# A decoder step on eight cores: the first norm applied after the first three up tiles, both means begun from four tiles, and another order for the first weights

## The chip, the cores and the metric

The program runs on the 8 cores of one Trainium2 chip, each core with its own 128 tokens and its own decode token, without traffic between them. The metric is the device time of the slowest core in microseconds (us), the median of several runs. A difference between two kernels is judged by runs of both on the same chip.

## The reference, cut to what matters

One layer of a hybrid decoder. The part after the two branches is where most of the change lies:

```python
mixed = sigmoid(g_ssm) * ssm_out + sigmoid(g_attn) * attn_out
x = layer_norm(ALPHA * x + mixed @ w_out, ln1_g, ln1_b)     # norm 1 of 2
hid = square(relu(x @ w_up))                                # 1024 -> 4096
x = layer_norm(ALPHA * x + hid @ w_down, ln2_g, ln2_b)      # norm 2 of 2

def layer_norm(x, g, b):
    mu = mean(x); var = mean(square(x - mu))
    return (x - mu) * rsqrt(var + LN_EPS) * g + b
```

All is float32. Ahead of it stand the input projection (of all tokens for B, K, V and the 16 x tiles, of a core's own 129 columns for the rest), a Mamba-2 scan and a stick-breaking attention.

## The kernel before, in words

The kernel is written engine by engine in raw instructions; semaphores set all order, and each engine runs its own list from the top. TensorE (PE) is the engine that the rest is built around. A **unit** is one 1024x128 weight tile (512 KB): units are numbered in the order in which PE uses them (`U_DT`, `U_B` four, `U_Q` eight, `U_K` two, `U_V`, `U_C`, then 16 slots of a z and an x tile, then gates, branches, `U_OUT`, `U_UP`, `U_DOWN`). The DMA queue of SyncE (SP) loads them in that same order into a ring of 5 tiles, and from the gates on of 15 (`MORE` further ones in the tile named `late`); a load waits in its queue until the tile that it replaces was used, and every later load waits behind it. The tile of `U_DT`, `U_B` and `U_B + 1` are loaded by ScalarE's own queue (L833 to L842).

Units that see all tokens (B, K, V, x) run in three passes of split fp32: ScalarE (ACT) rounds a tile to fp32r (`wh`), VectorE (DVE) subtracts to get the rest (`wl`), and PE does hi*hi, hi*lo, lo*hi (L387 to L389). The input x is split in the same way, tile by tile of 128 channels (`split_x`), as it lands. At the start PE goes through the eight x tiles k: the dt product of tile k (L439), unit B0 of tile k-1, unit B1 of tile k-3. The four zero matmuls after dt of tiles 0 and 1 (L448) keep PE busy.

From the output projection on all is small: 129 columns per core, features on the partitions, 8 tiles of 128x129 for the 1024 features (`res`). A unit there is 8 matmuls (16 records in the trace), each 128x128 weights with 129 columns. Output tile o goes to PSUM bank o % 5; the PE may start tile o once tile o-5 was evacuated. DVE adds the residual as each tile ends (`res = ALPHA * x + PSUM`, L1394, L1420), GpSimd (POOL) adds up tiles 0 to 5 (L1540), and when the last tile is there:

- PE: the column sums of the POOL sum and of tiles 6 and 7 by a matmul with ones (`mean`, L753, L756)
- DVE: the mean (L1398), then `res - mean` in five pieces (L1401); ACT: their squares (L785); PE: the column sums of the eight squares (`variance`, L763), and in the first norm eight matmuls whose results nobody reads (L773)
- ACT: square root; DVE: reciprocal (L1404), then tile by tile the product (L1413), and scale and shift by g and b, four tiles on ACT, four on DVE (L1409)
- first norm: the up units follow, whose first one waits tile by tile for the normed `res`; ACT does the relu, POOL the square. Second norm: SP sends y out in four pairs of tiles.

## Time and profile before

| | |
|---|---|
| median of 3 runs | 703.25 us (703.08 to 704.74) |
| the profiled execution's own time | 703.96 us, 1.86 us more than its span |
| span of its slowest core (3) | 702.1 us |
| spans of the eight cores | 694.0 to 702.1 us |
| busy on core 3: PE, DVE, ACT, POOL | 98%, 46%, 46%, 28% |
| granted TensorE clock, mean of a core | 0.955 to 0.966 |

The span runs from the first to the last instruction of a core; the traced execution took 0.7 us more than the median. A granted clock of 1.00 is 2.4 GHz, 0.50 is 1.2 GHz; this kernel also shows long stretches at 0.81. "Idle before, releaser" behind a row is the time in which the engine stood still before it, and whose end it waited for. The profile shows 8 cores; where no core is named, the rows are core 3's.

### The profile page before, as it was taken

The page shows a single profiled execution, that of the slowest core. Times are in us where ns is not written, and L with a number is a line of the kernel's source. Part 1 is how long each engine was busy: PE and PEld are TensorE (multiplying, and loading weights), DVE is VectorE, ACT ScalarE, POOL GpSimd, SP SyncE. Part 2 cuts the span into 40 slices and gives each one's busy share as a digit, 9 for nine tenths or more (in the row PEclk, how much of TensorE's full clock was granted, in tenths as well). Part 3 has the DMA queues.
Part 4 walks back from the last instruction along what each step waited for, and adds up shares of the span by engine and source line. Part 5 has one row for each costly group of instructions (what it writes and reads, how often), then busy time and mean ns, then how long its engine had stood idle before and what let it go on. Part 6 is the DMA issues. An engine that isn't in the chain of part 4 may idle for free.

```text
span 702.1 us, 12867 instructions; the slowest of 8 cores (694.0 to 702.1 us)
## 1 busy us (share of the span) xinstructions
PE 687.3 (98%) x5330; PEld 663.4 (94%) x5330; DVE 325.9 (46%) x528; ACT 325.4 (46%) x531; POOL 199.2 (28%) x309
## 2 busy tenths in 40 slices
PE   8999999999999999999999999999999999999994
PEld 7899989999999999999999999999999999999994
DVE  3456432065777777787887777740110220000003
ACT  3364422145878887887777787751100021110002
POOL 0035114340334444354445443531000111110000
PEclk9999899999999999999999999988988898889998
DMA  9662834172111222222222211399997757889910
GB/s 240 198 178 75 242 89 120 46 187 83 42 66 63 79 79 80 78 74 81 79 80 80 57 52 59 114 305 346 266 276 247 249 163 251 241 247 274 293 39 31
DMA packets 36121, 102.65 MB, mean 146 GB/s; under 512 B 4928, under 2 KB 12512, under 8 KB 36064
## 3 DMA queue, kind: packets, MB, share of 16 engines
q1 hardware_dynamic: 28912, 93.29, 43.8%
q0 software_dynamic: 2112, 5.27, 2.6%
q10 hardware_dynamic: 5040, 3.28, 1.6%
q8 instruction: 42, 0.69, 0.4%
q14 instruction: 15, 0.12, 0.1%
HBM read 98.83 MB, written 2.99 MB: 145 GB/s over the span
## 4 chain that ended last, share of the span: by engine, by line
PE 93%; DVE 2%; ACT 2%; DMA 2%; issue 0%; ACTq 0%
PE PS L717 32%; PE PS L387 13%; PE PS L388 12%; PE PS L389 12%; PE PS L416 7%; PE PS L422 5%; PE PS L648 4%; PE PS L615 2%; PE PS L632 2%; DMA ring<-w 2%; ACT work L785 1%; PE PS L763 1%; PE PS L537 1%; PE PS L593 1%; PE PS L595 1%; PE PS L439 0%
## 5 line engine op out<-in xcount | busy, mean ns | idle before, releaser
L387 PE MATMUL PS<-xh,wh 128*128 128x342 f32 x552 | 182.5, 331 | 1.4 <-DVE wl L1087 1.1
L388 PE MATMUL PS<-xl,wh 128*128 128x342 f32 x552 | 176.5, 320 | 0.0
L389 PE MATMUL PS<-xh,wl 128*128 128x342 f32 x552 | 175.9, 319 | 0.0
L785 ACT ACTIVATE work<-work 128x1024 f32<-128x1024 f32 (+4 forms) x83 | 75.2, 914 | 139.7 <-DVE work L1401 117.5
L387 PEld LDWEIGHTS PS<-xh,wh 128*128 128x128 f32 x552 | 104.2, 189 | 5.5 <-issue 3.3
L388 PEld LDWEIGHTS PS<-xl,wh 128*128 128x128 f32 x552 | 104.3, 189 | 0.0
L389 PEld LDWEIGHTS PS<-xh,wl 128*128 128x128 f32 x552 | 104.1, 189 | 0.0
L1105 DVE SCALAR_TENSOR_TENSOR xs<-raw,convp_sb,xs 128x1028 f32<-128x1028 f32 x60 | 82.6, 1376 | 2.7 <-ACT xs L785 1.0
L1420 DVE SCALAR_TENSOR_TENSOR work<-work,PS 128x129 f32<-128x129 f32 x8 | 2.3, 290 | 121.1 <-PE PS L717 121.1
L416 PE MATMUL PS<-xo,ring 128*128 128x129 f32 (+1 forms) x448 | 55.8, 282 | 0.0
L416 PEld LDWEIGHTS PS<-xo,ring 128*128 128x128 f32 x448 | 53.8, 197 | 0.4 <-issue 0.4
L717 PE MATMUL PS<-work,late 128*128 128x129 f32 x400 | 53.0, 302 | 0.6 <-ACT work L785 0.6
L717 PEld LDWEIGHTS PS<-work,late 128*128 128x128 f32 x400 | 52.4, 217 | 0.9 <-issue 0.8
L785 ACT ACTIVATE late<-PS 128x129 f32<-128x129 f32 x48 | 13.1, 279 | 80.2 <-PE PS L717 80.2
L717 PE MATMUL PS<-late 128*128 128x129 f32 x352 | 40.3, 276 | 0.0
L717 PEld LDWEIGHTS PS<-late 128*128 128x128 f32 x352 | 40.1, 193 | 0.0
L1087 DVE TENSOR_TENSOR wl<-ring,wh 128x1024 fp32r<-128x1024 f32 x23 | 28.0, 1215 | 14.9 <-ACT wh L793 14.9
L717 PE MATMUL PS<-work,ring 128*128 128x129 f32 x240 | 32.5, 308 | 0.0
L717 PEld LDWEIGHTS PS<-work,ring 128*128 128x128 f32 x240 | 32.3, 223 | 0.0
L648 PE MATMUL PS<-work,btok 128*128 128x128 f32 x256 | 31.5, 277 | 0.0
L1545 POOL TENSOR_TENSOR late<-late 128x129 f32<-128x129 f32 x32 | 12.8, 401 | 65.4 <-ACT late L785 65.4
L1526 POOL DMA_DIRECT2D hl<-hlast x16 | 10.1, 630 | 75.1 <-DVE hlast L1328 75.1
(214 smaller groups left out, 1145.8 us busy)
## 6 DMA issues: line engine op xcount, KB each, us to landing
ring<-w SPq DMA_DIRECT2D x90, 512.0 KB, 5.6
late<-w SPq DMA_DIRECT2D x72, 512.0 KB, 5.3
work<-x SPq DMA_DIRECT2D x4, 513.0 KB, 11.0
big<-x SPq DMA_DIRECT2D x4, 513.0 KB, 16.8
big<-cum_scr SPq DMA_DIRECT2D x16, 128.0 KB, 4.1
ring<-w ACTq DMA_DIRECT2D x2, 512.0 KB, 10.1
kT_v<-h ACTq DMA_DIRECT2D x16, 64.0 KB, 3.9
hl<-hlast POOLq DMA_DIRECT2D x16, 64.0 KB, 4.6
```

Of the source, the lines that this page charges most:

```text
L387: mm(out, w_hi, hi, start=start, stop=False)
L388: mm(out, w_hi, lo, start=False, stop=False)
L389: return mm(out, w_lo, hi, start=False, stop=stop)
L416: op = mm(out, w[:, k, :], xo[:, k, 4 - before:CW], start=(k == 0), stop=(k == KT - 1))
L422: op = tr(PS[:, b0 + c // 4, 128 * (c % 4):128 * (c % 4) + 128], src[:, 128 * c:128 * c + 128], ident)
L615: op = mm(PS[64 * k:64 * k + 64, 7, 128:256], vtok[:, HALF * half + kb, 64 * kv:64 * kv + 64], wts[:, 512 * k + 128 * kb:512 * k + 128 * k ...
L632: op = mm(PS[:, 3 + k, :], qsplit[rows, a, :], ksplit[rows, b, keys], start=(i == 0), stop=(i == 2))
L648: op = mm(SIN if c < NCH - 1 else SOWN, btok[:, c, 128 * g:128 * g + 128], xw[:, 128 * c:128 * c + 128], start=(c in (0, NCH - 1)), stop=( ...
L717: op = mm(PS[:, o % OBANKS, 0:W], w[:, k, :], src[:, i, :], start=(i == 0), stop=(i == KT * len(us) - 1))
L785: return nc.scalar.activation(out, in_, f, **kw)
L1087: tt(lo, tile_at(u), hi.bitcast(F32), ALU.subtract).then_inc(s_wl, 1)
L1105: stt(xs[:, :], raw[:, k:k + ACCLEN], convp[:, ct, k:k + 1], xs[:, :], ALU.mult, ALU.add).then_inc(s_conv, 1)
```

## The change

Four things are changed.

1. **The mean in two steps.** `sums` takes a first mean from tiles 0 to 3 alone, while out tile 4 is still fresh (one more matmul with ones between the out units 4 and 5). DVE centres tiles 0 to 4 by it at once, and tiles 5 to 7 are built as `ALPHA * x - first mean` ahead of time, so that one addition of PSUM is left. The tiles thus hold values centred by an estimate, and the squares are taken from them. When the last tile is there, PE sums what is left of the mean and the squares (POOL has added up six tiles and their squares), and the variance is `mean(square) - mean^2`. The remaining mean is then taken off by DVE (tiles 0, 1) and POOL (2 to 7). Both norms have this. Scale and shift now are done by ACT for six tiles, by DVE for two.
2. **The first three up units run on data not yet normed.** ACT writes `scaled = g * res` (centred by the first mean only) and next to it two columns, g and b. A unit over these 131 columns gives W'(g*res), W'g and W'b; DVE and ACT apply mean, reciprocal of the deviation and shift afterwards (`finish_scaled`: copy of two columns, two operations of 128x129, then the relu). The eight matmuls without a reader are gone. The units from the fourth on read the normed `res` as before.
3. **The first weights.** `U_B` is loaded in two pieces (2 and 6 of its 8 k tiles) and split in two; `U_B + 1` is issued right behind instead of after the split of x tile 0; the zero matmuls after dt of tile 1 are gone.
4. **K earlier.** The first K tile is loaded ahead of the eight Q tiles (`LOADS`) and split by ACT after `first_tap(2)`, by DVE after `conv(2)`, instead of after Q tile 5 and after `keep_b(3)`. The second K tile is split after Q tile 6 instead of 7. The fifth Q tile's load now waits for the K split.

```diff
+LOADS = ([n for n in range(U_Q)] + [U_K] + [n for n in range(U_Q, U_K)] + [n for n in range(U_K + 1, N_UNIT)])
...
+FIRST = 4
+FOLD = 3
+ADDED = 12
+CENTRE = ((0, 2), (2, 4), (4, 5))
+BY_VECTOR = (2, 5)
+BY_SCALAR = tuple(n for n in range(KT) if n not in BY_VECTOR)
...
-                    if k < 2:
+                    if k == 0:
                         zeros(BRIDGE)
                 for n in range(2):
                     lag = 1 + 2 * n
-                    if k == lag:
-                        pe.wait_ge(s_wl, n + 1)
+                    if n == 0 and k == lag:
+                        pe.wait_ge(s_wl, 1)
+                    if k == lag + (FIRST_W if n == 0 else 0):
+                        pe.wait_ge(s_wl, split_done(U_B + n))
...
+            def sums(l, o, n):
+
+                total, squares = PS[:, 6, 256:256 + W], PS[:, 7, 0:W]
+                if n == FIRST:
+                    pe.wait_ge(s_acc, ADDED * l + 3)
+                    if l:
+                        pe.wait_ge(s_rstd, 5)
+                    mm(PS[:, 6, 0:W], ones, racc, start=True, stop=True).then_inc(s_mean, 1)
+                if n == KT - 1:
+                    pe.wait_ge(s_acc, ADDED * l + 4)
+                    mm(total, ones, racc, start=True, stop=False)
+                    pe.wait_ge(*evacuated(o + n - 1))
+                    mm(total, ones, res[:, n - 1, :], start=False, stop=False)
                     pe.wait_ge(*evacuated(o + n))
-                    op = mm(PS[:, 6, 0:W], ones, res[:, n, :], start=False, stop=(n == KT - 1))
-                op.then_inc(s_mean, 1)
-
-            def variance(l):
-                for c, (lo, hi) in enumerate(CENTRE):
-                    pe.wait_ge(s_sqs, len(CENTRE) * l + c + 1)
-                    for n in range(lo, hi):
-                        op = mm(PS[:, 7, 0:W], ones, sqs[:, n, :], start=(n == 0), stop=(n == KT - 1))
-                op.then_inc(s_var, 1)
+                    mm(total, ones, res[:, n, :], start=False, stop=True).then_inc(s_mean, 1)
+                    pe.wait_ge(s_acc, ADDED * l + 9)
+                    mm(squares, ones, sqs[:, 0, :], start=True, stop=False)
+                    pe.wait_ge(s_sqs, 6 * l + 6)
+                    for m in (n - 1, n):
+                        op = mm(squares, ones, sqs[:, m, :], start=False, stop=(m == n))
+                    op.then_inc(s_var, 1)
...
-            mean(0, O_OUT)
-            variance(0)
-            for n in range(KT):
-
-                mm(PS[:, 5, 0:W], ones, sqs[:, n, :], start=True, stop=True)
-            for n in range(UPT):
-                out_units(O_UP + n, [U_UP + n], res, (lambda i: normed(0, i)) if n == 0 else None)
+                sums(0, O_OUT, n)
+
+            def unit_of_scaled(n):
+
+                pe.wait_ge(*evacuated(O_UP + n - OBANKS))
+                w = weights(U_UP + n)
+                for k in range(KT):
+                    if n == 0:
+                        pe.wait_ge(s_scaled, k + 2)
+                    op = mm(PS[:, (O_UP + n) % OBANKS, 0:W + 2], w[:, k, :], scaled[:, k, :], start=(k == 0), stop=(k == KT - 1))
+                op.then_inc(s_unit, 1)
+
+            for n in range(FOLD):
+                unit_of_scaled(n)
+            for n in range(FOLD, UPT):
+                out_units(O_UP + n, [U_UP + n], res, (lambda i: normed(0, i)) if n == FOLD else None)
...
-            load(U_B)
+            act.dma_start(first[:, 0:cut_at], w_in[U_B - 1, :, 0:cut_at]).then_inc(s_first, 16)
+            act.dma_start(first[:, cut_at:], w_in[U_B - 1, :, cut_at:]).then_inc(s_w[place[U_B]], 16)
+            load(U_B + 1)
...
+            split_first()
             for k in range(KT):
                 split_x(k)
-                if k == 0:
-                    load(U_B + 1)
-                if k in (0, 2):
-                    split_w(U_B + k // 2)
+                if k == 1:
+                    split_rest()
+                if k == 2:
+                    split_w(U_B + 1)
...
+            def norm_tail(l, o):
                 for c, (lo, hi) in enumerate(CENTRE):
-                    act.wait_ge(s_ctr, len(CENTRE) * l + c + 1)
+                    act.wait_ge(s_ctr, 7 * l + c + 1)
                     fn(sqs[:, lo:hi, :], res[:, lo:hi, :], ACT.Square).then_inc(s_sqs, 1)
-                act.wait_ge(s_var, l + 1)
-                fn(nrm[:, 2, :], PS[:, 7, 0:W], ACT.Sqrt, bias=small[:, 0:1], scale=1.0 / D).then_inc(s_std, 1)
-                for n in range(0, KT, 2):
+                if l == 0:
+                    nc.scalar.copy(scaled[:, :, W:W + 2], lnp[:, 0:2, :].rearrange("p a n -> p n a")).then_inc(s_scaled, 1)
+                for n, before in ((KT - 3, (0, 1, 2, 3)), (KT - 2, (4, 5, 6)), (KT - 1, (7,))):
+                    act.wait_ge(*evacuated(o + n))
+                    fn(sqs[:, n, :], res[:, n, :], ACT.Square).then_inc(s_sqs, 1)
+                    if l == 0:
+                        for m in before:
+                            fn(scaled[:, m, 0:W], res[:, m, :], ACT.Copy, scale=lnp[:, 0, m:m + 1]).then_inc(s_scaled, 1)
+                act.wait_ge(s_rstd, 5 * l + 4)
+                fn(nrm[:, 2, :], nrm[:, 2, :], ACT.Sqrt, bias=small[:, 0:1]).then_inc(s_std, 1)
+                for n in BY_SCALAR:
                     act.wait_ge(s_nd, KT * l + n + 1)
                     g, b = lnp[:, 2 * l, n:n + 1], lnp[:, 2 * l + 1, n:n + 1]
...
+            for n in range(FOLD):
+                act.wait_ge(s_folded, 3 * n + 3)
+                fn(hid[:, n, :], hid[:, n, :], ACT.Relu, bias=fold_cols[:, 2 * n + 1:2 * n + 2], scale=-1.0).then_inc(s_uev, 1)
...
+            def residual(l, x, out, done):
+                for n in range(FIRST + 1):
+                    stt(res[:, n, :], x(n), ALPHA, out(n), ALU.mult, ALU.add).then_inc(done, 1)
+                dve.wait_ge(s_mean, 2 * l + 1)
+                ts(nrm[:, 0, :], PS[:, 6, 0:W], 1.0 / (128 * FIRST), None, ALU.mult).then_inc(s_rstd, 1)
+                dve.wait_ge(s_rstd, 5 * l + 1)
+                dve.wait_ge(*evacuated((O_DOWN if l else O_OUT) + FIRST))
                 for lo, hi in CENTRE:
                     tt(res[:, lo:hi, :], res[:, lo:hi, :], nrm[:, 0:1, :].to_broadcast([128, hi - lo, W]),
                        ALU.subtract).then_inc(s_ctr, 1)
+                for n in range(FIRST + 1, KT):
+                    stt(res[:, n, :], x(n), ALPHA, nrm[:, 0, :], ALU.mult, ALU.subtract).then_inc(s_ctr, 1)
+                for n in range(FIRST + 1, KT):
+                    dve.wait_ge(s_ctr, 7 * l + n - 1)
+                    tt(res[:, n, :], res[:, n, :], out(n), ALU.add).then_inc(done, 1)
+            def norm(l):
+                dve.wait_ge(s_mean, 2 * l + 2)
+                ts(nrm[:, 0, :], PS[:, 6, 256:256 + W], 1.0 / D, None, ALU.mult).then_inc(s_rstd, 1)
+                dve.wait_ge(s_rstd, 5 * l + 2)
+                tt(nrm[:, 1, :], nrm[:, 0, :], nrm[:, 0, :], ALU.mult).then_inc(s_rstd, 1)
+                dve.wait_ge(s_rstd, 5 * l + 3)
+                dve.wait_ge(s_var, l + 1)
+                stt(nrm[:, 2, :], PS[:, 7, 0:W], 1.0 / D, nrm[:, 1, :], ALU.mult, ALU.subtract).then_inc(s_rstd, 1)
+                if l == 0:
+                    dve.wait_ge(s_scaled, 3)
+                tt(res[:, 0:2, :], res[:, 0:2, :], nrm[:, 0:1, :].to_broadcast([128, 2, W]), ALU.subtract).then_inc(s_ctr, 1)
                 dve.wait_ge(s_std, l + 1)
                 v.reciprocal(nrm[:, 3, :], nrm[:, 2, :]).then_inc(s_rstd, 1)
-                dve.wait_ge(s_rstd, 2 * l + 2)
-                dve.wait_ge(s_sqs, len(CENTRE) * (l + 1))
+                dve.wait_ge(s_rstd, 5 * l + 5)
+                dve.wait_ge(s_ctr, 7 * l + 7)
...
+            def finish_scaled(n):
+                dve.wait_ge(s_unit, U_UP + n + 1)
+                col = fold_cols[:, 2 * n:2 * n + 2]
+                at = PS[:, (O_UP + n) % OBANKS, :]
+                copy(col, at[:, W:W + 2]).then_inc(s_folded, 1)
+                dve.wait_ge(s_folded, 3 * n + 1)
+                stt(hid[:, n, :], nrm[:, 0, :], col[:, 0:1], at[:, 0:W], ALU.mult, ALU.subtract).then_inc(s_folded, 1)
+                dve.wait_ge(s_folded, 3 * n + 2)
+                tt(hid[:, n, :], hid[:, n, :], nrm[:, 3, :], ALU.mult).then_inc(s_folded, 1)
...
+            def add_rest(l, o):
+                pool.wait_ge(s_mean, 2 * l + 1)
+                pool.wait_ge(s_ctr, 7 * l + 3)
+                pool.wait_ge(*evacuated(o + FIRST + 1))
+                tt(racc, res[:, FIRST, :], res[:, FIRST + 1, :], ALU.add).then_inc(s_acc, 1)
+                for m in range(1, FIRST + 2):
+                    pool.wait_ge(s_sqs, 6 * l + (m // 2 + 1 if m <= FIRST else m - 1))
+                    if m > 1:
+                        pool.wait_ge(s_acc, ADDED * l + 3 + m)
+                    tt(sqs[:, 0, :], sqs[:, 0, :], sqs[:, m, :], ALU.add).then_inc(s_acc, 1)
+            def centre(l):
+                pool.wait_ge(s_rstd, 5 * l + 2)
+                for lo in (2, 4, 6):
+                    if l == 0:
+                        pool.wait_ge(s_scaled, lo + 3)
+                    if lo == 6:
+                        pool.wait_ge(s_sqs, 6 * l + 6)
+                    tt(res[:, lo:lo + 2, :], res[:, lo:lo + 2, :], nrm[:, 0:1, :].to_broadcast([128, 2, W]),
+                       ALU.subtract).then_inc(s_acc, 1)
             add_up(0, O_OUT)
```

Where the order of instructions matters, the lists read as follows ("waits" names the semaphores that a row waits for).

PE at the first norm, before: the last out unit (L717), then `mean` (L753, L756), `variance` (L763), the eight without a reader (L773) and the first up unit, which waits for each normed tile (s_ln).

```order
L717 MATMUL PS<-work,late 128x129 [waits s_w5,s_bev]
L717 MATMUL PS<-work,late 128x129 x7
L753 MATMUL PS<-xown,cst_sb 128x129 [waits s_acc]
L756 MATMUL PS<-work,cst_sb 128x129 [waits s_bev] x2
L763 MATMUL PS<-work,cst_sb 128x129 [waits s_sqs] x3
L763 MATMUL PS<-work,cst_sb 128x129
L773 MATMUL PS<-work,cst_sb 128x129 x8
L717 MATMUL PS<-work,late 128x129 [waits s_ln_even,s_w6,s_bev]
```

The same place in the changed kernel: L742 is the last out unit, L785 to L789 the mean, L791 and L794 the squares, L809 the first two up units on `scaled` (the tile `hT_v`).

```order
L742 MATMUL PS<-work,late 128x129 [waits s_w5,s_bev]
L742 MATMUL PS<-work,late 128x129 x7
L785 MATMUL PS<-xown,cst_sb 128x129 [waits s_acc]
L787 MATMUL PS<-work,cst_sb 128x129 [waits s_bev]
L789 MATMUL PS<-work,cst_sb 128x129 [waits s_bev]
L791 MATMUL PS<-late,cst_sb 128x129 [waits s_acc]
L794 MATMUL PS<-late,cst_sb 128x129 [waits s_sqs]
L794 MATMUL PS<-late,cst_sb 128x129
L809 MATMUL PS<-hT_v,late 128x131 [waits s_scaled,s_w6,s_bev]
L809 MATMUL PS<-hT_v,late 128x131 [waits s_scaled] x7
L809 MATMUL PS<-hT_v,late 128x131 [waits s_w7,s_bev]
```

Between the last out unit and the first up unit stand 6 matmuls instead of 19, and the up unit no longer waits for normed tiles.

ACT at the start in the changed kernel: the loads of the dt weights, of `U_B` in two pieces and of `U_B + 1` stand ahead of all work, and the first piece's split ahead of x tile 0.

```order
L877 DMA ring<-wdt 128x256
L878 DMA ring<-w 128x256
L879 DMA ring<-w 128x768
L873 DMA ring<-w 128x1024
L885 ACT_TABLE_LOAD
L885 CAST wh<-ring 128x256 [waits s_first]
L836 CAST xh<-work 128x1026 [waits s_x0]
L836 CAST xh<-work 128x1026 [waits s_x1]
L890 CAST wh<-ring 128x768 [waits s_w1]
```

Before, the list was dt weights, `U_B` whole, x tile 0, the load of `U_B + 1`, the split of `U_B`, x tile 1: one load has moved ahead of the first wait, and the larger part of `U_B`'s split behind x tile 1.

## Rows read from the trace of the kernel before

**Rows 1.** The page: busy time of PE, share of the span, instructions.

```profile
PE 687.3 (98%) x5330; PEld 663.4 (94%) x5330; DVE 325.9 (46%) x528; ACT 325.4 (46%) x531; POOL 199.2 (28%) x309
```

**Rows 2.** Span and mean granted clock of three cores.

```profile
core 2: 701.9 us, clock 0.955
core 3: 702.1 us, clock 0.956
core 6: 701.6 us, clock 0.958
```

**Rows 3.** The chain that ended last, first norm: start, us, what.

```profile
557.92 0.27 PE PS L753 x2
...
558.89 0.30 DVE work L1398
...
562.65 0.97 DVE work L1404
...
564.62 1.47 PE PS L717 x10
```

**Rows 4.** Stretches of core 3: PE, PEld, DVE, ACT, POOL busy, clock, DMA share, GB/s.

```profile
550.00:557.00 7.00, 7.00 (x55) 7.00 (x54) 0.87 (x3) 0.00 (x0) 1.11 (x3) 0.81 0.75 256
561.00:573.00 12.00, 11.38 (x98) 11.11 (x98) 3.79 (x13) 3.56 (x10) 1.39 (x4) 1.00 0.29 108
580.00:600.00 20.00, 20.00 (x153) 20.00 (x152) 0.00 (x0) 2.57 (x10) 3.61 (x9) 0.81 0.80 245
635.00:685.00 50.00, 50.00 (x450) 50.00 (x449) 2.03 (x7) 0.00 (x0) 2.15 (x5) 1.00 0.64 195
```

**Rows 5.** The same view of core 6.

```profile
24.00:28.00 4.00, 4.00 (x21) 2.81 (x21) 4.00 (x5) 2.74 (x4) 0.00 (x0) 0.57 0.97 305
580.00:620.00 40.00, 40.00 (x317) 40.00 (x317) 0.00 (x0) 5.30 (x20) 8.05 (x20) 0.86 0.82 256
```

**Rows 6.** Timeline of the second norm, DVE: start, us, what.

```profile
689.61 0.29 DVE L1420 SCALAR_TENSOR_TENSOR work<-work,PS 128x129 f32<-128x129 f32 x1 [6.86 <-PE PS L717]
...
690.48 0.29 DVE L1398 TENSOR_SCALAR work<-PS 128x129 f32<-128x129 f32 x1 [0.58 <-PE PS L756]
...
694.19 0.96 DVE L1404 RECIPROCAL work<-work 128x129 f32<-128x129 f32 x1 [1.87 <-ACT work L785]
...
697.71 0.35 DVE L1409 TENSOR_SCALAR work<-work,colp_sb 128x129 f32<-128x129 f32 x1
```

**Rows 7.** Groups by shape: busy, mean ns | idle before.

```profile
L1481 POOL TENSOR_TENSOR big<-big,cown 128x256 f32<-128x256 f32 x16 | 26.8, 1675 | 1.4
L1540 POOL TENSOR_TENSOR xown<-xown,work 128x129 f32<-128x129 f32 x8 | 3.5, 433 | 33.7 <-DVE work L1420 26.9 <-DVE work L1394 6.8
```

**Rows 8.** Timeline of the start, core 3.

```profile
14.32 0.43 PE L387 MATMUL PS<-xh,wh 128*128 128x342 f32 x1 [1.07 <-DVE wl L1087]
...
16.98 1.23 DVE L1087 TENSOR_TENSOR wl<-ring,wh 128x1024 fp32r<-128x1024 f32 x1 [0.44 <-ACT wh L793]
...
21.70 0.64 PE L439 MATMUL PS<-big,ring 128*32 128x258 f32 x8
```

**Rows 9.** ACT on cores 2 and 6, split of the second B tile.

```profile
17.00 1.04 ACT L793 CAST wh<-ring 128x1024 fp32r<-128x1024 f32 x1 [2.69 <-DMA ring<-w]
20.74 1.04 ACT L793 CAST wh<-ring 128x1024 fp32r<-128x1024 f32 x1 [5.13 <-DMA ring<-w]
```

**Rows 10.** Transfers of the first 30 us, core 3.

```profile
DMA packets 2766, 7.61 MB, mean 254 GB/s; under 512 B 703, under 2 KB 975, under 8 KB 2765
```

**Rows 11.** PE's one wait between 37 and 150 us.

```profile
PE PS L537 <- DVE dec L1179: 0.3, 1, 0.3
```

**Rows 12.** Timeline of the Q units: the second conv on DVE, PE from the fourth Q tile.

```profile
59.61 3.94 DVE L1105 SCALAR_TENSOR_TENSOR xs<-raw,convp_sb,xs 128x1028 f32<-128x1028 f32 x3
72.68 6.67 PE L416 MATMUL PS<-xo,ring 128*128 128x129 f32 x48
```

**Rows 13.** The page: loads of weight tiles, us to landing.

```profile
ring<-w SPq DMA_DIRECT2D x90, 512.0 KB, 5.6
```

112 lines of the change are left out of this document (67 added, 45 removed).

## The prediction

> **What bounds the kernel now.** The page comes first: PE is busy for 98% of the span [rows 1], every other engine for under half. So the end moves only by what changes in PE's list, in PE's few waits, in PE's clock, or behind PE's last matmul. The view of all cores comes second, since the slowest one counts: cores 2, 3 and 6 lie within 0.5 us of each other, at low clocks [rows 2]. What helps only one of them does not help the kernel. Third, the chain shows where PE stands still. From 557.92, the end of the last out unit, to 564.62, the start of the first up unit, there are 6.70 us in which PE has only small matmuls to do and otherwise follows DVE, ACT and DVE again [rows 3]. The second norm has the same shape without any PE work behind it: from 689.61, the last tile's evacuation, to 698.06, the end of the last scale and shift [rows 6]. Fourth, the stretches of core 3 show a granted clock of 0.81 in the out and up units and 1.00 in the down units; in between, around the first norm, it is 1.00 from 561 to 573, where DMA too is at 0.29 instead of 0.75 and more [rows 4]. That rest is part of what the change touches.
>
> **The first norm.** The profiled execution took 703.96 us and its span was 702.1; I sum against 703.96 and take off 0.7 at the end, because the median is 703.25. All times here are core 3's. A matmul with ones costs 0.27 at clock 0.81, two records [rows 3]. What stands on the path after the change:
> - the extra matmul between out units 4 and 5: +0.27, so the last out unit ends at 558.19. It waits for POOL's sum of tiles 0 to 3, ready one out unit earlier (POOL 0.43 per tile, [rows 7]), so no wait.
> - the last tile's evacuation, 0.04 to start and 0.29 as in [rows 6]: 558.52; the mean's last matmul 0.07 later, to 558.86.
> - three matmuls for the squares: 0.81, to 559.67. Their operands: ACT's square of tile 7, 0.32 from 558.54, done in time; POOL's six additions at 0.43 and a little, some 3 us from the evacuation of tile 5, which ends two out units (4.3 us) earlier. DVE's centring work, about 2 us, fits in the same units.
> - the first up unit can start at 559.67; its eighth matmul needs ACT's last scaled tile at about 559.2. No wait.
>
> So PE resumes at 559.67 instead of 564.62: **-4.95**. The price behind it: three units with 131 for 129 columns, 2.2 us each at this clock, +0.10. The norm itself now runs beside these three units, 6.5 us: DVE's reciprocal ends near 561.6, eight products and two scale-shifts take the 2.9 us they take now [rows 6], the normed tiles are there by about 564.5 to 565.5, and up unit 3 begins at 566.2. DVE's `finish_scaled`, some 1 us per unit, then ends by 568.5; PE needs the first of these banks for up unit 5, at 570.5. With the clock at 1.00 both margins shrink by about 1 us and remain. Should they be gone, each microsecond counts fully.
>
> **The clock at the first norm.** At present core 3 works from 564.62 to about 573 at 1.00, then returns to 0.81 [rows 3, 4]. With PE and the loads hardly pausing, I do not see what should bring the rest about: core 3 had 0.81 before the norm, in the up units, and 1.00 only around the pause and in the down units, which begin after the up units' end. Without the rest, those 8.7 us of work last 8.7 / 0.81, **+2.0**. The bounds are 0 (the rest comes anyway) and 2.0. Core 6 has a mean of 0.86 across the up units [rows 5] and changes between the levels on its own; it would lose less. The Trainium skill, TensorE: Matmul & The Clock Gate, section Seeing it yourself, tells of a peak-current limiter that takes the cores of a die to 13/16 of the clock (0.81) in dense work and holds it while the load lasts. By that rule the rest goes; the 1.00 of the down units in [rows 4] does not agree with it, since PE is as dense there.
>
> **The second norm.** After the evacuation at 689.61 the mean stands at the same distance, 0.87 [rows 6]. Three DVE operations of 0.33 (mean, its square, variance) lead to 691.47; the squares' matmuls, six records of 0.11, end within that. Square root 0.4, so the reciprocal starts at 691.9 instead of 694.19. The last eight products and the scale-shifts keep their 2.9 us: DVE has two fewer, ACT two more. The extra matmul earlier costs 0.22 at clock 1.00. Together **-2.1**. POOL now takes the rest of the mean off six tiles, in three operations of 258 columns; no such one is in the trace. Twice the 129 columns of [rows 7] is 0.87 each, done at 693.4, before DVE wants tile 6 at 694.5. The 128x256 operation of [rows 7], run beside a busy DVE, took 1.675; three of those end at 695.8 and would give back 1.0. I take the former, as it is the same place in the program, and DVE has a reciprocal and pauses there. In the Trainium skill, SBUF — State Buffer, section Who interferes with whom, a DVE instruction with two SBUF inputs contends with a reading GpSimd instruction: the products are such, which speaks for part of the 1.0.
>
> **K earlier.** PE's one wait between 37 and 150 us is 0.3, for DVE, which was late with the second K tile's split [rows 11]. Both splits move forward: **-0.3**. The fifth Q tile's load now stands behind the K split on SP's queue, and all later loads behind it. That split is ready once `conv(2)` is over at 63.55 [rows 12], at about 64.9; landing takes 5.6 [rows 13], so 70.5. PE comes to this tile at 72.68 + 2.2 = 74.9 [rows 12]. The margin is 4.4 us; the loads behind it wait for PE's Q units as before.
>
> **The start.** On core 3 the first B matmul waits for its split until 14.32, and the second tile's low part is ready at 18.21 [rows 8]. A first piece of a quarter lands earlier, so B0 of tile 0 can follow dt of tile 1 at about 12.3, 2.0 sooner. But dt of tile 4 at 21.70 also needs B1's first step, and that one needs the second tile's split. On cores 2 and 6 this tile came only at 17.00 and 20.74 [rows 9], and there all that PE does sooner ends in a longer wait. It is issued some 5 us sooner now, behind `U_B` in the same queue, at the cost of the x tiles beside it: 512 KB at 254 GB/s [rows 10] is 2.0 us for one or the other. Gain between 0 and 2.0, I take **-1.0** for cores 2 and 3. The loss side: core 6's clock fell to 0.57 on average from 24 to 28 [rows 5], after PE had waited for that tile. Longer waits on cores 2 and 3 could bring the same there: 4 us at 0.57 lose 1.7.
>
> **Sum.** -4.95 + 0.10 + 2.0 - 2.1 - 0.3 - 1.0 = -6.25. On core 2 the terms are the same within 0.2; core 6 loses less of the clock and ends sooner. 703.96 - 6.25 - 0.7 = **697.0 us**.
>
> **The rivals.**
> - *The rest of the clock comes anyway.* For it: on core 6 the clock changed without a pause; the squares' matmuls are light. Against: [rows 4]. The time is 697.0 - 2.0 = 695.0. Chance 0.24.
> - *The start gives nothing or loses.* The second tile lands no earlier and the x tiles later, PE waits longer and the clock falls to 1.2 GHz for a while. +1.0 to +2.7: 698.0 to 699.7. For it: [rows 9], and DMA is the scarce thing there. Chance 0.14.
> - *POOL or DVE is late in a norm.* POOL at 1.675 costs 1.0 in the second norm; late normed tiles before up unit 3 cost up to 1 more: 698.0 to 699.0. Chance 0.10.
> - *The low clock stays on through the down units.* They take 57.7 us before 689.6, nearly all at 1.00 [rows 4]. If the pause at the norm is what frees them, they would run at 0.81: 57.7 x 0.23 = +13.3, time 710. It outweighs the gains from 27 us of down units at 0.81 on. Against: the clock went back to 0.81 after the pause and rose again only with the down units, so it seems to hang on them. Chance 0.04.
> - *The change does not do what it says*, since a unit or norm waits for something unseen: within 0.3% of before. Chance 0.03.
>
> The forecast itself, 696.0 to 698.0, has 0.45. The range 694.0 to 699.8 leaves out about 2 in 10: the last two rivals, and a start or a clock better than I allow. About 0.3% (2.1 us) is what a measurement of this kernel tells from no change; faster by more 0.93, within 0.03, slower 0.04.
>
> **What would show it.** The first up matmul of core 3 follows the last out matmul by 1.5 us instead of 6.7; no row between them waits over 0.4. The stretch from there on shows 0.81 on cores 2 and 3; 1.00 would speak for the first rival. The second reciprocal starts 2.3 us after the last evacuation instead of 4.6. The wait for `dec` is gone, and no Q unit waits for a load. The eighth dt product comes about 1 us sooner on cores 2 and 3. The prediction is wrong if a slow core is made slow by something here costed at nothing: PE ahead of up units 3 or 5, or the x tiles.

## The result, and the profile after

The changed kernel takes 695.91 us (median of 6 runs, 695.04 to 711.81) and the kernel before 703.61 us beside it: a ratio of 0.9888, 95% interval 0.9874 to 0.9903, or 7.7 us less. The forecast was 697.0, its own range 696.0 to 698.0, the wide one 694.0 to 699.8. The 711.81 is an execution in which one die's cores ran at a lower clock; such executions are left out of every ratio in this document, while a median holds all of a kernel's executions. The profiled execution took 694.35 us.

The page's line of busy times and the spans, to be set against [rows 1, 2]:

```profile
PE 681.5 (98%) x5290; PEld 658.4 (95%) x5290; DVE 330.2 (48%) x544; ACT 330.0 (48%) x547; POOL 206.7 (30%) x323
```

```profile
core 2: 691.9 us, clock 0.956
core 3: 692.6 us, clock 0.958
...
core 6: 691.6 us, clock 0.960
```

PE has 40 records fewer and is still at 98%. Core 3 is the slowest again, and the three cores end 9.5 to 10.0 us earlier, at nearly the same mean clocks.

The first norm in the chain of core 3 (start, us, what), against [rows 3]:

```profile
549.92 6.00 PE PS L742 x45
555.91 0.27 PE PS L785 x2
...
557.19 0.54 PE PS L794 x4
557.73 5.69 PE PS L809 x48
563.42 4.67 PE PS L742 x35
```

All of it is PE now. From the last out unit's end to the first up unit are 557.73 - 555.91 = 1.82 us where 6.70 stood, and 1.6 of them are six matmuls with ones at 0.27 (two records each). The norm itself runs beside the folded units:

```profile
558.60 0.96 DVE L1497 RECIPROCAL work<-work 128x129 f32<-128x129 f32 x1
...
559.93 2.43 ACT L824 ACTIVATE work<-work,colp_sb 128x129 f32<-128x129 f32 x6 [1.36 <-DVE work L1509]
```

ACT's last shift ends at 559.93 + 2.43 = 562.36, and unit 3, which takes the normed tiles, begins 1.06 us later without a wait.

Besides the pause itself something smaller has gone. In the kernel before, the first up unit followed the normed tiles one by one: it took 2.28 us, and every next one 1.79 at the same clock (core 3 before, its first and second up unit):

```profile
564.62:566.90 2.28, 2.27 (x17) 2.17 (x18) 1.86 (x8) 1.25 (x3) 0.00 (x0) 1.00 0.00 0
566.90:568.68 1.78, 1.78 (x18) 1.78 (x17) 0.00 (x0) 0.28 (x1) 0.40 (x1) 1.00 0.00 0
```

That is 0.48 us more which the folded units cover. The stretches of core 3 (PE, PEld, DVE, ACT, POOL busy, clock, DMA share, GB/s), against [rows 4]:

```profile
510.00:558.00 48.00, 48.00 (x362) 47.87 (x361) 6.96 (x25) 4.34 (x15) 7.50 (x17) 0.81 0.81 252
558.00:562.00 4.00, 4.00 (x37) 4.00 (x37) 3.79 (x15) 2.48 (x7) 1.65 (x3) 0.98 0.64 184
562.00:600.00 38.00, 38.00 (x288) 38.00 (x287) 2.23 (x8) 6.30 (x21) 7.74 (x19) 0.81 0.84 246
...
627.00:680.00 53.00, 53.00 (x477) 53.00 (x476) 3.83 (x14) 1.58 (x5) 3.78 (x9) 1.00 0.62 192
```

The rest at clock 1.00 around the norm has shrunk from about 12 us to about 4; it is not gone. The down units are at 1.00 as before.

The second norm, timeline of core 3, against [rows 6]:

```profile
683.16 0.29 DVE L1483 TENSOR_TENSOR work<-work,PS 128x129 f32<-128x129 f32 x1 [6.86 <-PE PS L742]
...
684.40 2.31 POOL L1671 TENSOR_TENSOR work<-work 128x258 f32<-128x258 f32 x3 [12.00 <-DVE work L1487]
...
685.53 0.96 DVE L1497 RECIPROCAL work<-work 128x129 f32<-128x129 f32 x1
...
686.90 2.43 ACT L824 ACTIVATE work<-work,colp_sb 128x129 f32<-128x129 f32 x6 [1.40 <-DVE work L1509]
```

The reciprocal starts 2.37 us behind the last evacuation (4.58 before), the last scale and shift ends 6.17 us behind it (8.45 before).

Core 6, the latest of the first 40 us before, at its split of the second B tile in the changed kernel (against [rows 9]) and in its waits of PE from 8 to 36 us, before and then after:

```profile
18.24 1.05 ACT L832 CAST wh<-ring 128x1024 fp32r<-128x1024 f32 x1 [2.02 <-DMA ring<-w]
```

```profile
PE PS L387 <- DVE wl L1087: 3.2, 2, 3.0
```

```profile
PE PS L410 <- DVE xl L1157: 1.4, 1, 1.4
PE PS L462 <- DMA work<-x: 1.2, 1, 1.2
PE PS L410 <- DVE wl L1153: 0.4, 1, 0.4
```

The second tile's split comes 2.5 us earlier, and the wait of 3.0 for it has gone. But two waits for x tiles, 1.4 and 1.2 us, have come, so that PE waits 3.0 us in all instead of 3.2. Its clock from 24 to 28 us is 1.00 where [rows 5] had 0.57: 30 matmul records instead of 21, which is 1.2 us of work.

For the sum I cut each core's time at eight marks: end of the start (the eighth dt product begins), first copy of the K stage by DVE, first operation of attention, first evacuation of the gate and of the out stage, last relu, last evacuation, end. Before minus after in the stretches between them, first for core 3 of this comparison, then for the mean of the eight cores, then for the mean of the eight cores on a chip at full clock (two of the runs below):

```
stretch                    core 3   mean of 8   mean of 8, full clock
start                       0.48      1.65        2.23
to the K copy               0.69      0.42        1.03
K to attention              0.79      0.14        0.02
attention to gate          -0.06     -0.08       -0.08
gate, SSM, out              0.37     -0.03        0.09
first norm and up units     4.35      4.71        5.37
down units                 -0.17     -0.74       -0.29
second norm and outputs     3.05      2.07        1.66
sum (span)                  9.50      8.14       10.03
```

### The profile page after: what moved, and what is told of

The parts are those of the page before. It is cut to its first block, busy times and chain, and to the rows that moved or that the text cites. A ratio compares the mean times of both kernels' runs of the same rounds, so it can differ in the third digit from the quotient of the medians.

```text
span 692.6 us, 12854 instructions; the slowest of 8 cores (687.0 to 692.6 us)
## 1 busy us (share of the span) xinstructions
PE 681.5 (98%) x5290; PEld 658.4 (95%) x5290; DVE 330.2 (48%) x544; ACT 330.0 (48%) x547; POOL 206.7 (30%) x323
## 4 chain that ended last, share of the span: by engine, by line
PE 94%; DMA 2%; ACT 2%; DVE 1%; ACTq 0%; issue 0%; DVEq 0%
PE PS L742 31%; PE PS L410 13%; PE PS L411 12%; PE PS L412 12%; PE PS L439 7%; PE PS L445 5%; PE PS L673 4%; PE PS L640 2%; DMA ring<-w 2%; PE PS L657 2%; ACT work L824 1%; PE PS L809 1%; PE PS L618 1%; PE PS L562 1%; PE PS L620 1%; DVE work L1366 0%
## 5 line engine op out<-in xcount | busy, mean ns | idle before, releaser
L824 ACT ACTIVATE work<-work 128x1024 f32<-128x1024 f32 (+3 forms) x73 | 71.9, 987 | 22.2 <-DVE work L1373 20.5
L824 ACT ACTIVATE late<-work 128x129 f32<-128x129 f32 (+1 forms) x12 | 3.8, 345 | 110.2 <-DVE work L1477 88.5
L742 PE MATMUL PS<-work,late 128*128 128x129 f32 x352 | 47.8, 308 | 0.0
L742 PEld LDWEIGHTS PS<-work,late 128*128 128x128 f32 x352 | 47.4, 223 | 0.0
L742 PE MATMUL PS<-late 128*128 128x129 f32 x352 | 40.2, 276 | 0.0
L742 PEld LDWEIGHTS PS<-late 128*128 128x128 f32 x352 | 39.9, 193 | 0.0
L742 PE MATMUL PS<-work,ring 128*128 128x129 f32 x240 | 32.7, 308 | 0.0
L742 PEld LDWEIGHTS PS<-work,ring 128*128 128x128 f32 x240 | 32.4, 223 | 0.0
```

The source lines that it names most:

```text
L742: op = mm(PS[:, o % OBANKS, 0:W], w[:, k, :], src[:, i, :], start=(i == 0), stop=(i == KT * len(us) - 1))
L824: return nc.scalar.activation(out, in_, f, **kw)
```

## The experiments

They ran on three chips that grant nearly the full clock all through: the kernel before takes 682.4 to 683.5 us there instead of 703.6, and the profiled executions have no stretch at 0.81. So the runs are set against the kernel before on the same chip, and the expectations' absolute times, where they were written for the first chip, are to be read as differences. This was not planned and became a test of its own: the same change with the low clock taken away.

**The norms alone.** The changed kernel with the old start and the old order of K's weights:

```diff
-LOADS = ([n for n in range(U_Q)] + [U_K] + [n for n in range(U_Q, U_K)] + [n for n in range(U_K + 1, N_UNIT)])
+LOADS = [n for n in range(N_UNIT)]
...
-            act.dma_start(first[:, 0:cut_at], w_in[U_B - 1, :, 0:cut_at]).then_inc(s_first, 16)
-            act.dma_start(first[:, cut_at:], w_in[U_B - 1, :, cut_at:]).then_inc(s_w[place[U_B]], 16)
-            load(U_B + 1)
...
+            load(U_B)
...
+                if k == 0:
+                    load(U_B + 1)
```

> The changed kernel with the old start (loads, splits, zero products) and the old order of the K weights: only the two norms and the folded up units are new. T1 (what I believe: the norms carry nearly all of the gain, as the two traces show 6.6 us of the 9.4 us in the stretches of the two norms): ratio to the kernel before about 0.990, that is 1.2 to 1.4 us above the changed kernel, 696.5 to 697.5 us. Rival T2 (the start and the K order are worth as much as the trace's 1.7 to 2.5 us until the attention stage suggest): 698 to 699 us. Rival T3 (start and order are worth nothing, the difference until attention is the clock's chance): within 0.5 us of the changed kernel. The first norm should show the same PE stall of about 1.7 us and the same short rest of 3.9 us at clock 1.00.

Measured: 676.25 us, ratio 0.9906 (0.9886 to 0.9927), 6.2 us below the kernel before. Against the changed kernel, whose ratio at full clock is 0.9837 (below), that is 4.7 us too slow: even T2, the start and K order worth as much as the traces suggest, was too small.

**The loads alone.** The kernel before with the new start and the new K order.

> The kernel before with the changed kernel's start and its order of the K weights, the norms as before. The mirror of the run with the norms alone. T1: 1.2 to 1.4 us below the kernel before, about 702.3 us (ratio 0.998). T2: 2 us or more below it, 701.5 us or less. T3: within 0.5 us of it, 703.1 us or more. Over the eight cores the end of the eighth product with the dt weights should come some 1.6 us earlier in the mean than before (before 33.2 us, changed 31.6 us), if that difference belongs to the start's code and not to that one execution. If the two single parts do not add up to the whole change, the rest is the clock.

Measured: 679.31 us, ratio 0.9950 (0.9932 to 0.9969), 3.1 us below. That is T2: the start and K are worth more than twice my 1.3 us. The eighth dt product is at 31.4 us in the mean, as expected if the start's code does it. From there to the first K copy all eight cores need 53.8 to 54.0 us; with the old order it is 54.3 to 55.5 in the run above.

**The whole change and the kernel before, at full clock.**

> The changed kernel itself, on the chip on which the single parts were run and which grants nearly the full clock all through (mean 0.99 and over on every core, against 0.96 where the two kernels were first compared). The two single parts gave 0.9906 (norms) and 0.9950 (loads). T1 (the parts add up, and the smaller gain of the first comparison, 0.9888, is what the low clock takes back): ratio 0.985 to 0.987, 672 to 673.5 us. Rival T2 (the parts overlap, the loads' gain shrinks once the norms are new): 0.988 or more, 674.5 us or above. In the stretches, on every core: eighth dt product to first K copy 53.9 us as with the loads alone (54.7 us with the old order), first evacuation of the gate to last relu of the up stage 145.5 us as with the norms alone (150.7 us with the old norm).

Measured: 671.99 us, ratio 0.9837 (0.9823 to 0.9852), 10.7 us below: rather more than T1. The product of the parts' ratios is 0.9856, which their own intervals cover together with 0.9837: within the noise the parts add up. From the first evacuation of the gate to the last relu it is 145.4 us on every core, and 53.8 to 54.0 us to the first K copy.

> The kernel before, one profile of it on the chip with nearly the full clock, so that stretches can be set against the changed kernel's at the same clock. By the runs of parts I expect, against the changed kernel on the same chip: eighth dt product 1.6 us later in the mean over the cores and some 4 us later on the latest core; from there to the first K copy 54.7 us against 53.9 us; from the gate's first evacuation to the last relu of the up stage 150.7 us against 145.4 us; from the last down evacuation to the end about 11.6 us against 9 us.

Measured: 683.64 us in the profiled execution; eighth dt product at 33.4 us in the mean and 35.5 on the latest core, against 31.1 and 32.1 for the changed kernel; 54.9 to the first K copy; 150.8 from gate to last relu; 11.5 us from the last evacuation to the end against 9.9. The latest core's gain was 3.4 us, not 4. A single execution says little of a latest core: in eight profiles of kernels with the changed start it stands at 32.1 to 33.2 us, in a ninth at 35.2; with the old start (three profiles) at 35.5 to 37.0. The means over the cores lie at 31.1 to 31.9 and at 33.0 to 33.4.

**The length of the pause.** Two runs ask what a pause of PE at the first norm costs. In the first no up unit is folded; everything else of the new norm stays:

```diff
-FOLD = 3
+FOLD = 0
```

> The changed kernel with no folded up unit: the two-step mean, the sums on POOL and the late centring stay, the six scaled copies and the two extra columns go, and the first up unit waits for the normed tiles as in the kernel before. By my sum the reciprocal comes about 2.6 us after the last evacuation and the first normed tile about 1 us later, so PE stalls about 4.2 to 4.8 us in the place of 1.7 us. T1 (the stall counts in full): 2.6 to 3.1 us slower than the changed kernel, 698.5 to 699.0 us. Rival T2 (the clock gives a longer pause back: after the longer stall it rests longer at 1.00, as it did before for 12.7 us against 3.9 us, worth about 1.6 us): only 1.0 to 1.5 us slower, about 697.0 us. The stretch at clock 1.00 after the norm tells them apart: 3.9 us by T1, 8 us or more by T2.

Measured: 677.96 us, ratio 0.9930 (0.9916 to 0.9944) against 0.9837, so some 6 us slower than the changed kernel. Both theories are wrong, on the side that neither thought of. The stretch from the out stage's first evacuation to the last relu is 76.7 us in the mean, as good as the 76.9 of the kernel before, although the pause itself is shorter: from the first matmul of the sums to the first up unit are 4.6 us against 6.8. So the two-step mean does shorten the pause, by 1.9 us after its extra matmul, and 1.7 of them are lost again. In the second run PE waits for the last normed tile ahead of the folded units:

```diff
+            pe.wait_ge(*normed(0, KT - 1))
             for n in range(FOLD):
                 unit_of_scaled(n)
```

> The changed kernel in which PE also waits, ahead of the first folded up unit, until the last tile is normed: a pause of about 6.5 to 7 us in the matmuls, as long as in the kernel before, with everything else as in the changed kernel. T1 (the length of the rest at clock 1.00 after the norm goes by the length of the pause): the rest is 12 us or so again, the up units take about 1.6 us less in sum than in the changed kernel, and of the 5 us that the pause costs 3.4 us show: about 699.3 us. Rival T2 (the rest's length is independent of the pause and goes by the place in a period of about 50 us): the rest stays about 4 us and the whole 5 us shows, about 701 us.

Measured: 679.54 us, ratio 0.9960 (0.9945 to 0.9975), by the ratios 8.4 us slower than the changed kernel (7.5 by the medians on their two chips), where 3.4 or 5 were expected. In the traces the pause is 4.9 us longer and the stretch 6.9 us. What both overlooked stands in PE's waits from 540 to 560 us and in the stretches, core 2 of each: first the kernel before, then no unit folded, then the pause.

```profile
PE PS L763 <- ACT work L785: 1.1, 1, 1.1
PE PS L717 <- ACT work L785: 0.6, 1, 0.6
```

```profile
552.00:555.00 3.00, 3.00 (x26) 2.89 (x25) 1.29 (x6) 1.13 (x3) 0.40 (x1) 1.00 0.05 11
```

```profile
PE PS L742 <- ACT work L824: 2.9, 1, 2.9
```

```profile
546.00:549.00 3.00, 2.36 (x11) 2.39 (x12) 1.90 (x9) 2.43 (x6) 0.00 (x0) 0.50 0.03 11
549.00:552.00 3.00, 3.00 (x16) 3.00 (x16) 0.00 (x0) 0.28 (x1) 0.40 (x1) 0.50 0.27 38
```

```profile
PE PS L809 <- ACT work L825: 4.7, 1, 4.7
```

```profile
549.00:552.00 3.00, 2.11 (x9) 2.12 (x10) 0.30 (x2) 0.83 (x3) 0.00 (x0) 0.50 0.00 0
552.00:555.00 3.00, 3.00 (x18) 3.00 (x18) 0.81 (x3) 0.31 (x1) 0.00 (x0) 0.59 0.05 8
```

With one unbroken wait of 2.9 or 4.7 us the granted clock falls to 0.50, which is 1.2 GHz, and PE issues 16 to 18 matmul records in 3 us where the kernel before issues 26 at 1.00. The kernel before has as long a norm, but its waits are broken up: 8 matmuls of squares and 8 fillers stand between them, and its clock stays at 1.00. Without folded units the stretch is 1.2 us longer on cores 2, 5 and 6, where the low clock lasts longer, than on the other five. That the low clock costs the missing 1.7 and 2.0 us follows from these rows; that the fillers are what prevents it was not tested, since no run has the shorter pause with fillers in it. Whether a longer pause buys a longer rest at 1.00 in a stage that runs at 0.81 could not be seen on these chips; that question of the second run stays open.

**One folded unit.**

```diff
-FOLD = 3
+FOLD = 1
```

> The changed kernel with one folded up unit in the place of three. The first trace of the changed kernel shows the folded units running from 557.55 us and the normed tiles ready at about 562.4 us, 0.9 us ahead of the first unit that takes them. One folded unit covers 1.8 us, so PE waits for the first normed tile at about 559.4 us until about 560.2 us, and then for one tile every 0.4 us where a step of a unit takes 0.22 us: T1 some 2 to 2.5 us slower than the changed kernel. Rival T2: the tiles come as fast as the unit takes them once the first is there, 1 us slower or less. Without a folded unit the cost was 5.3 us less the changed kernel's by the first run of parts, 678.0 against what the changed kernel will show here.

Measured: 674.07 us, ratio 0.9865 (0.9848 to 0.9882), 2.1 us slower, at the lower end of T1. The stretch from the out stage to the last relu grows by 1.6 us to 73.15 on every core, with one wait of 1.08 us before unit 1. So out of the 5.2 us between no and three folded units the first brings 3.6 and the other two 1.6. The remaining 0.5 us may be the start, whose latest core is at 33.2 us in the profiled execution against 32.1.

**Weaving the first folded unit into the sums.** Five of its steps are put between the sums of the first norm:

```diff
                     mm(total, ones, res[:, n - 1, :], start=False, stop=False)
+                    between((0, 1))
                     pe.wait_ge(*evacuated(o + n))
                     mm(total, ones, res[:, n, :], start=False, stop=True).then_inc(s_mean, 1)
+                    between((2, 3))
```

> The changed kernel with the first folded unit's steps 0 to 4 put between the sums of the first norm (0 and 1 ahead of the wait for the last evacuation, 2 and 3 behind the mean, 4 ahead of the last squares). PE's rest of about 1.65 us between the out stage and the first folded unit is mostly waits for the last evacuation, its square and its scaled copy. T1 (those waits are filled): 0.8 to 1.2 us faster than the changed kernel, with the mean and the normed tiles later by 0.3 us at most, inside their margin of 0.9 us. Rival T2 (the mean comes later by as much as is woven in, the normed tiles miss their margin): no gain, a wait for normed tiles ahead of the fourth up unit.

Measured: 672.08 us, ratio 0.9840 (0.9825 to 0.9855): the same as the changed kernel. The stretch is 0.27 us shorter on every core. I had taken PE's 1.6 us for waits, though the rows say otherwise. Core 1 of the changed kernel at full clock:

```profile
543.07 0.39 PE L785 MATMUL PS<-xown,cst_sb 128*128 128x129 f32 x2
...
543.68 0.49 PE L789 MATMUL PS<-work,cst_sb 128*128 128x129 f32 x2
544.00 0.39 PE L791 MATMUL PS<-late,cst_sb 128*128 128x129 f32 x2
544.23 0.61 PE L794 MATMUL PS<-late,cst_sb 128*128 128x129 f32 x4
544.67 0.50 PE L809 MATMUL PS<-hT_v,late 128*128 128x131 f32 x3
```

Six matmuls at 0.22 us from start to start are 1.33 of the 1.60 us. Only 0.27 was to be had, and all of it was.

**The K order undone, and the second B tile's load late.** The first has the old order of K's loads and splits with the new start. The second is the changed kernel with `load(U_B + 1)` behind ACT's first split of x, as in the kernel before:

```diff
-            load(U_B + 1)
...
             for k in range(KT):
                 split_x(k)
+                if k == 0:
+                    load(U_B + 1)
```

> The changed kernel with the old order of the K weights (loads and splits), the new start kept. T1 (the order of the K weights is worth the 0.9 us by which the stretch from the eighth dt product to the first K copy is shorter in the mean, 53.9 against 54.7 us, and up to 1.6 us on the slowest core): 0.8 to 1.6 us slower than the changed kernel. Rival T2 (the old order loses only when the old start has delayed the ring, so with the new start nothing is left): within 0.3 us of the changed kernel, the stretch 53.9 us again.

Measured: ratio 0.9867 (0.9835 to 0.9898), against 0.9837 (0.9823 to 0.9852) for the changed kernel; the four executions behind the ratio took 672.26 to 676.53 us. By the ratios it is 2.0 us slower, but the intervals overlap, so the time alone settles nothing. The stretch to the first K copy is 54.3 to 55.3 us, mean 54.6; in the changed kernel it is 53.8 to 54.0. That is 0.7 us, just under T1's 0.8 to 1.6, and clear of T2's nothing. Some 0.5 of it is on every core, 0.3 at the wait for `dec` that [rows 11] had; no core waits over 0.5 for a split, and the waits of 0.8 and 1.0 us on cores 4 and 5 have no releaser in the profile. A long wait for the split shows in the kernel before at full clock, on four of its cores, from 0.9 us to this one (core 5, PE's waits from 60 to 92 us):

```profile
PE PS L387 <- DVE wl L1087: 1.7, 1, 1.7
```

> The changed kernel with the load of the second B tile issued where the kernel before issued it, behind ACT's first split of x; the first B tile's cut, the zero products and the K order stay new. T1 (the gain of the start is mostly the second tile's earlier landing, on the latest core above all): 1 to 2.5 us slower than the changed kernel, eighth dt product in the mean over the cores at 32 to 33 us and over 34.5 us on the latest. Rival T2 (the gain is mostly that the first tile's first blocks are split early): within 0.5 us. Rival T3 (the second tile's load competes with the x pieces): up to 0.5 us faster.

Measured: 678.38 us, ratio 0.9930 (0.9913 to 0.9948), more than 6 us slower than the changed kernel: T1 more than twice over. The eighth dt product is at 37.3 us in the mean and 39.4 on the latest core, later than in the kernel before. Here is core 4 of three kernels: the load's issue and the split of the second B tile, PE's waits, and a stretch. First the late load:

```profile
10.21 0.33 ACTq L873 DMA_DIRECT2D ring<-w  x1
...
22.26 1.04 ACT L832 CAST wh<-ring 128x1024 fp32r<-128x1024 f32 x1 [5.67 <-DMA ring<-w]
```

```profile
PE PS L410 <- DVE wl L1154: 5.0, 1, 5.0
```

```profile
25.00:30.00 5.00, 5.00 (x22) 3.81 (x22) 5.00 (x5) 3.83 (x6) 0.00 (x0) 0.50 0.76 267
```

Then the kernel before:

```profile
7.45 0.34 ACTq L834 DMA_DIRECT2D ring<-w  x1
...
18.58 1.04 ACT L793 CAST wh<-ring 128x1024 fp32r<-128x1024 f32 x1 [4.61 <-DMA ring<-w]
```

```profile
PE PS L387 <- DVE wl L1087: 2.5, 2, 2.3
```

```profile
20.00:25.00 5.00, 4.07 (x19) 2.89 (x20) 5.00 (x5) 4.14 (x5) 0.00 (x0) 0.66 0.96 343
```

And the changed kernel:

```profile
2.15 1.31 ACTq L873 DMA_DIRECT2D ring<-w  x1
...
17.30 1.05 ACT L832 CAST wh<-ring 128x1024 fp32r<-128x1024 f32 x1 [1.03 <-DMA ring<-w]
```

```profile
PE PS L410 <- DVE wl L1153: 0.3, 1, 0.3
```

```profile
20.00:25.00 5.00, 5.00 (x39) 4.16 (x41) 3.13 (x3) 3.00 (x3) 0.00 (x0) 1.00 0.81 258
```

Issued at 10.2, 7.5 or 2.2 us, the tile is split at 22.3, 18.6 or 17.3; PE waits 5.0, 2.5 or 0.3 us for it; and with the two longer waits the clock is at 1.2 GHz for a few us, so the wait costs again. The cut of the first tile, with the second load behind it, makes matters worse, because ACT comes to that load only after the wait for the first blocks. On these rows the start's gain goes with the second tile's early issue. What the cut of the first tile and the missing zero matmuls bring by themselves no run shows.

**The first x piece ahead of the first blocks of B.**

```diff
-            split_first()
             for k in range(KT):
                 split_x(k)
+                if k == 0:
+                    split_first()
```

> The changed kernel in which ACT and DVE split the first x piece ahead of the first two blocks of the first B tile: in the trace of the changed kernel ACT waits for those two blocks until 9.3 us and more while the first x piece had landed at 6.3 to 8.2 us. T1 (the first product of the B tile waits for both, and the split of x costs 1.05 us on ACT behind the tile's): the products with the B tile begin about 1 us earlier, but the eighth dt product goes by the landing of the last x pieces, so 0 to 0.4 us of gain. Rival T2 (the start is bound by the sum of PE's work from there on): 0.8 to 1.0 us of gain.

Measured: 673.12 us, ratio 0.9846 (0.9831 to 0.9861), against 0.9837 (0.9823 to 0.9852): no gain, T1 at zero. The latest core's eighth dt product is at 35.0 us in the profiled execution, so it may even cost; but the changed start itself once had 35.2, and the runs do not tell.

**A better version.** The woven unit, and the last tile's scale and shift on DVE:

```diff
-BY_VECTOR = (2, 5)
+BY_VECTOR = (2, 5, 7)
```

> The kernel with the woven first folded unit (its stretch from the gate to the last relu was 0.3 us shorter than the changed kernel's), and besides the last tile of each norm is scaled and shifted on DVE in the place of ACT: in the changed kernel ACT's six shifts end some 1.4 us behind DVE's last product (2.43 us from 661.30 against 663.20 at the same chip). With five on ACT they end 0.4 us earlier, and DVE's third shift of 0.34 us ends at about the same time. T1: the end 0.3 to 0.4 us earlier, in sum 0.5 to 0.7 us faster than the changed kernel. Rival T2 (the tail goes by the four output transfers' issue and landing, 0.5 us apiece on one queue, not by the last shift): no more than 0.3 us.

Measured: 671.70 us, ratio 0.9829 (0.9809 to 0.9849), nothing to tell from the changed kernel's 0.9837. On core 1 the last scale and shift ends 6.02 us behind the last evacuation, against 6.17: DVE now ends last in ACT's place. T2's result, for another reason than T2's.

## Why the prediction was right, and which of its steps were not

**The first norm (-4.95): right in sum, by two errors that nearly cancel.** The mechanism holds: PE resumes without a wait over 0.4, and without folded units, at full clock, the stretch is as long as before. But PE resumes 1.82 us after the last out unit, where the working has 558.19 to 559.67, 1.48. It let the mean end at 558.86, where it ended before, though the last out unit now ends 0.27 later; PE's own six matmuls, not the evacuation, fill the time. So PE comes 4.6 us sooner, not 4.95. In return the working put at nothing that the first up unit had been held up by the normed tiles, 0.48 us. The margin of the normed tiles is 1.06 us; foreseen were 0.7 to 1.7. The rival's fear for POOL in the second norm is settled by the row of three operations in 2.31 us, 0.77 each where I had taken 0.87, and not 1.675.

**The clock at the first norm (+2.0): mis-sized.** The rest at 1.00 does not vanish, it lasts 4 us instead of 12. At full clock the stretch of norm and up units shrinks by 5.37 us, on core 3 at low clock by 4.35; so the clock took back 1.0. Part of the size is the price of a low stretch: the working takes 1 / 0.81, or 23% more, but PE issues 288 records in 38 us at 0.81 and 477 in 53 us at 1.00, 19% more. A rest lost whole would have cost about 1.6. The two bounds, 0 and 2.0, hold it, and neither the forecast's "without the rest" nor the rival's "the rest comes anyway" is what happened. On core 6 the stretch shrinks by 5.4, as the working said that core would lose less. What decides the length of the rest is not shown. The Trainium skill's limiter (TensorE: Matmul & The Clock Gate, section Seeing it yourself) agrees with the level, 0.81. That it holds while the load lasts does not agree with the 4 us at 0.98 in which PE did not pause, nor with the down units at 1.00, nor with the chips of the experiments, where eight cores run the same dense units at a mean of 0.997.

**The second norm (-2.1): right to 0.2.** The end of the last scale and shift moved by 8.45 - 6.17 = 2.28 us. The extra matmul of 0.22 is in the down units' -0.17. The outputs then landed 0.8 us quicker on core 3, which the change does not explain: over the eight cores the stretch to the end gained 2.07 and, at full clock, 1.66.

**K earlier (-0.3): mis-sized.** I read the one wait of core 3. The gain there was 0.69, over the eight cores 0.42 in the mean. At full clock it is 1.0: 0.5 on the cores with the one wait of 0.3, and more on the four that waited 0.9 to 1.7 us for the K tile's split. In the first comparison's profile before, no core waited over 0.3 there, so the larger size belongs to the executions as much as to the change. The Q loads behind the split cost nothing, as foreseen.

**The start (-1.0): mis-sized, and its place was right.** On core 3 it was 0.48 and on core 2 1.08. But over the cores it is 1.65 and at full clock 2.2, and on the latest core 3.4 to 3.9. The working put the price on both sides, more bandwidth for the tile and less for x. The loss side came in part: core 6 now waits 1.4 and 1.2 us for x tiles where it waited 3.0 for the weights. But the clock stays at 1.00 there, and that side the working saw only as a possible loss.

**Not in the sum:** 0.79 us between K and attention. Core 3 before had a clock of 0.83 from 147 to 154 us, and in the changed kernel 1.00; over the eight cores the difference is 0.14 in the mean, and at full clock 0.02. So it seems to belong to that execution.

So the forecast, 1.1 us above the median, missed its own range by 0.1 us, and the wide range held. The sum for core 3 was 3.3 us short of the 9.5 between the two profiled executions: 1.0 of clock, 0.8 of chance before attention, 0.8 of second norm and outputs, 0.4 each of K and the out stage, and 0.5 of the first norm, against 0.5 too much for the start. The medians lie only 7.7 us apart, and so nearer to the forecast than these profiles do; that much of its nearness is luck.

At full clock the change brings 10.7 us instead of 7.7. Of the 1.9 us by which the mean over the cores differs, 0.7 lie in norm and up units and 0.45 in the down units, which I put down to the clock; 1.2 lie in start and K, where executions differ by as much; the second norm goes the other way. The rest is which core is slowest. In the kernel before at full clock it is the one that starts latest, and the new start helps it most; on the first chip it is a core of the die with the longest low clock, whose start was not late.

## What to carry to other kernels

A step that PE can do with unnormalised tiles, finished later with two columns, is worth the whole pause it covers, and a little more; shortening the pause by 1.9 us without covering it was worth only 0.2, as the clock fell to 0.50. The filler matmuls had gone with it; that keeping them would have saved the clock is likely, but was not run. Price a change of the start on the core where it hurts most, not on the one that is slowest in the profiled execution, and read a wait on all cores before it is called small. Count the matmuls in an apparent gap before planning to fill it.

## What the runs showed of the hardware

- The kernel before took 703.6 us in the first comparison and 682.4 to 683.5 on the three chips of the experiments, with mean granted clocks of 0.96 and 0.997. Of the 20.0 us between the mean spans 18.2 lie between the gate and the last relu, where the first has its long stretches at 0.81. Whether that goes with the chip or with the moment is not known.
- One unbroken wait of PE of 2.9 us or 4.7 us at the first norm went with a granted clock of 0.50 that reached over the next matmuls (without folded units 0.50 in both stretches of 3 us from 546 to 552), and it cost 1.7 to 2.0 us by the stretches; two waits of 1.1 and 0.6 us with small matmuls around them left the clock at 1.00. At the start, one wait of 3.0 us went with 0.57, two of 1.4 and 1.2 us with 1.00.
- At 0.81 the same up and down units ran 19% slower than at 1.00 (7.6 and 9.0 matmul records per us), not 23%.
- Three POOL operations of 258 columns took 0.77 us each beside a DVE with short operations, against 0.43 for one of 129 columns [rows 7].
- A transfer issued 5.3 us earlier (2.15 instead of 7.45) was split only 1.3 us earlier, in a start where DMA is busy for 0.96 to 0.98 of its time from 10 to 20 us; one issued 2.8 us later was split 3.7 us later.
